# Windowed attention in an encoder block: the value products, normalisation and transposes of each item one step later in the written order

## The chip, the cores and the metric

The kernel runs on the 8 NeuronCores of one Trainium2 chip, each core doing an eighth of the sequence with no exchange between them. The metric is the device time of the slowest core, in microseconds (us).

## The reference

One layer of an encoder block over x of 16384 x 1024. A projection of the normed input feeds a bidirectional retention branch and a windowed attention branch; both are gated and merged, and an output projection adds to x. The change lies in the attention branch alone:

```python
aq = _rmsnorm(aq.reshape(B, S, 16, 64), q_norm_g)        # 16 query heads
ak = _rmsnorm(ak.reshape(B, S, 4, 64), k_norm_g)         # 4 key/value heads
...
# per block i of 128 queries, keys of blocks i-1, i, i+1
s = einsum(qi, ki) * scale + alibi;  s = where(valid, s, -inf)
m = maximum(max(s), sink);  p = exp(s - m)
denom = sum(p) + exp(sink - m)
o = einsum(p / denom, vi)
...
y_a = (silu(ag) * att) @ w_attn_o
merged = sigmoid(mr) * y_r + sigmoid(ma) * y_a
return x + merged @ w_out
```

## The kernel before, in words

The program is written out by hand, one instruction stream for each engine, with semaphores between them. A core owns 2048 tokens, 16 blocks of 128 queries. Long stages before the attention make the retention states, the retention output and the attention's queries and keys; they are not touched.

**The attention stage** is a loop over steps. `step_of(st)` (L304) splits step st into a query block qb = st // 6, a half of the heads p and a key block kb = st % 3. Three consecutive steps, of kb 0, 1 and 2, make an **item** k (128 queries, 8 heads), so there are NSTEP = 96 steps (L356) and 32 items; item k has steps 3k, 3k+1 and 3k+2. The loops of all engines run over NSTEP + 24 = 120 iterations. In this text S(n), V(n), G(n) and T(k) are four kinds of TensorE work:

- **S(n)**, `scores_att` (L1575, matmuls on L1586): the scores of step n, as two products of 128 x 512, u = 0 and 1, into two of the three PSUM banks 0 to 2 in turn. A bank may be written again once VectorE has read it: product v = 2n+u waits for `pt_done` >= v-2, so u = 1 of S(n) waits for the first half of the table product of step n-1.
- **V(n)**, `values_att` (L1589, matmuls on L1599): 8 small matmuls of the weights of step n with the values, adding up over an item's three steps in banks 3 and 4. There is one such pair of banks. So V(3k+3), the first of item k+1, waits until item k is normalised, by `e.wait_ge(nr_done, st // 3)` on L1596.
- **G(n)**, `gate_group_att` (L1611, matmuls in `chain`, L1243): from step 24 on, one dense product of 8 matmuls in each iteration, 96 in all. Their kinds go in groups of 24: 8 "g" (attention gate), then "m" (merge gate) and "y" (attention output projection), in the order of `DENSE` (L332). They need only the items of earlier blocks and fill the steps; after step 95 they run alone.
- **T(k)**, `att_transposes` (L1604, L1608): 4 transposes of the normalised item k. `item_of` (L362) says in which iteration it stands. It and the G products take their PSUM bank from a ring of three (`RING2`, L368; `ring2_bank`, L1557).

**The other engines.** ScalarE does `tanh_gate` (L822, for "g" and "m"), `exp_scores` (two exponentials, L801) of step st+2, and `attT_copy` (L828) of the transposed item. VectorE does `gate_product` (L1209 for "g", L1219 for "y"), `alibi_product` (two products with the bias table, L1172) of step st+2, and `normalise` (L1183, L1188, L1194), the sum with the sink, the reciprocal and the scaling. GpSimd multiplies each "g" gate into the transposed attention (L537), after `atc_done` >= 8*tb + 8, the copy of the last item of four blocks; VectorE's "g" product number c needs GpSimd's product c-2 done (L1207), as there are two gate buffers. The weights of step n lie in one of three pairs of buffers `PT`, free again after V(n-3).

Each engine works in written order. In iteration st, TensorE has

```python
gate_group_att(st_i)                # G(st)
if st_i + 2 < NSTEP:
    scores_att(st_i + 2)            # S(st+2)
if item_of(st_i) is not None:
    att_transposes(item_of(st_i))   # T(k) at st = 3k+4
if st_i < NSTEP:
    values_att(st_i)                # V(st)
```

and VectorE `gate_product(st)`, `alibi_product(st+2)` and, at st = 3k+2, `normalise(k)`.

After the loop comes the output projection, 32 dense chains with the residual added by VectorE (L1238) and stored by SyncE.

Of the kernel before, what the change touches and what calls it, by code (L numbers as in the profile page):

```python
# [18 lines left out]
NOWN = TOK // 128  # L19
# [83 lines left out]
def build():  # L103
# [22 lines left out]
    def A(off_kb, nbytes, dt, pat=None, **kw):  # L126
        off = int(off_kb * 1024)
        v = arena[:, off:off + nbytes].bitcast(dt)
        if pat is not None:
            v = v.rearrange(pat, **kw)  # L130
        return v
# [71 lines left out]
    st = A(47, 96, F32, "p (h s) -> p h s", h=4)  # L203
# [100 lines left out]
    def step_of(st):  # L304

        return st // 6, st % 6 // 3, st % 3
# [49 lines left out]
    NSTEP = 6 * NOWN  # L356

    def gate_of(st):
        g = st - 24
        return None if g < 0 else (g // 24,) + DENSE[g % 24]  # L360

    def item_of(st):  # L362

        k = (st - 4) // 3
        return k if st >= 4 and (st - 4) % 3 == 0 and k < 2 * NOWN else None


    RING2 = []  # L368
# [472 lines left out]
    def prog_dve(e):  # L841
# [319 lines left out]
        def alibi_product(st):  # L1161
            qb, p, kb = step_of(st)
            for u in range(2):
                v = 2 * st + u
                e.wait_ge(ex_done, v + 1)
                if v == 0:
                    e.wait_ge(et_done, 16)
                    e.wait_ge(kvx_done, 18)
                    e.wait_ge(qss_done, NOWN)
                if v >= 6:  # L1170
                    e.wait_ge(av_done, v // 2 - 2)
                e.tensor_tensor(out=PT[v % 6].rearrange("p (g t) -> p g t", g=4),  # L1172
                                in0=banks[v % 3].rearrange("p (g t) -> p g t", g=4),
                                in1=Etab[:, 8 * p + 4 * u:8 * p + 4 * u + 4, kb, :], op=ALU.mult).then_inc(pt_done, 1)

        def normalise(k):
            p = k % 2
            e.wait_ge(av_done, 3 * k + 3)
            if k == 0:
                e.wait_ge(es_done, 2)  # L1180
            if k >= 1:
                e.wait_ge(rec_done, k)
            e.tensor_tensor(out=den.rearrange("p (u g) -> p u g", u=2), in0=o_ps[:, :, :, 64],  # L1183
                            in1=esink[:, 8 * p:8 * p + 8].rearrange("p (u g) -> p u g", u=2), op=ALU.add).then_inc(den_done, 1)
            e.wait_ge(den_done, k + 1)
            if k >= 1:
                e.wait_ge(nr_done, k)
            e.reciprocal(out=rec, in_=den).then_inc(rec_done, 1)  # L1188
            e.wait_ge(rec_done, k + 1)
            if k == 0:  # L1190
                e.wait_ge(qtr_done, NOWN)
            if k >= 2:
                e.wait_ge(atr_done, k - 1)
            e.tensor_tensor(out=att_tok[k % 2].rearrange("p (g u d) -> p u g d", g=4, u=2), in0=o_ps[:, :, :, 0:64],  # L1194
                            in1=rec.rearrange("p (u g) -> p u g", u=2).unsqueeze(3).to_broadcast([128, 2, 4, 64]),
                            op=ALU.mult).then_inc(nr_done, 1)

        def gate_product(st):
            d = gate_of(st)
            if d is None or d[1] == "m":  # L1200
                return
            tb, kind, j = d
            c = 8 * tb + j
            if kind == "g":
                n = th_no("g", c)
                e.wait_ge(th_done, n + 1)
                if c >= 2:  # L1207
                    e.wait_ge(gt3_done, c - 1)
                e.scalar_tensor_tensor(out=gate[c % 2], in0=th[n % 2], scalar=1.0, in1=bank2("g", c), op0=ALU.add,  # L1209
                                       op1=ALU.mult).then_inc(gu_done, 1)  # L1210
            else:
                n = th_no("m", c)
                e.wait_ge(th_done, n + 1)
                e.wait_ge(y3_done, c + 1)
                if c == 0:
                    e.wait_ge(qtr_done, NOWN)
                if c >= 2:
                    e.wait_ge(mg3_done, c - 1)
                e.scalar_tensor_tensor(out=tmpm[c % 2], in0=th[n % 2], scalar=1.0, in1=bank2("y", c), op0=ALU.add,  # L1219
                                       op1=ALU.mult).then_inc(yu_done, 1)  # L1220
# [3 lines left out]
        for st_i in range(NSTEP + 24):  # L1224
            gate_product(st_i)
            if st_i + 2 < NSTEP:
                alibi_product(st_i + 2)
            if st_i < NSTEP and st_i % 3 == 2:
                normalise(st_i // 3)


        for i in range(NOWN):
# [7 lines left out]
    def prog_pe(e):  # L1240
        def chain(out, lhs, rhs, n=8):
            for k in range(n):
                ins = e.matmul(out, lhsT=lhs(k), rhs=rhs(k), start=(k == 0), stop=(k == n - 1))  # L1243
            return ins
# [312 lines left out]
        def ring2_bank(kind, c):  # L1557

            g = RPOS2[(kind, c)]
            if g >= 3:  # L1560
                k0, c0 = RING2[g - 3]
                if k0 == "g":
                    e.wait_ge(gu_done, c0 + 1)
                elif k0 == "m":
                    e.wait_ge(th_done, th_no("m", c0) + 1)
                elif k0 == "y":
                    e.wait_ge(yu_done, c0 + 1)
                else:
                    e.wait_ge(atc_done, c0 + 1)
            else:  # L1570
                e.wait_ge(qn_done, NOWN)
                e.wait_ge(qc_done, NOWN)
            return banks[5 + g % 3]

        def scores_att(st):  # L1575
            qb, p, kb = step_of(st)
            if st == 0:
                e.wait_ge(qn_done, NOWN)
                e.wait_ge(kc_done, 18)
                e.wait_ge(qc_done, NOWN)  # L1580
            for u in range(2):
                v = 2 * st + u
                if v >= 3:
                    e.wait_ge(pt_done, v - 2)
                hsl = slice(64 * u, 64 * (u + 1))
                e.matmul(banks[v % 3], lhsT=kTa[hsl, p, 128 * (qb + kb):128 * (qb + kb + 1)],  # L1586
                         rhs=qT[hsl, 4 * p:4 * p + 4, 128 * qb:128 * (qb + 1)], start=True, stop=True).then_inc(s_done, 1)

        def values_att(st):  # L1589
            qb, p, kb = step_of(st)  # L1590
            e.wait_ge(pt_done, 2 * st + 2)
            if st == 0:
                e.wait_ge(va_done, 18)
                e.wait_ge(vo_done, 3)
            if kb == 0 and st >= 3:
                e.wait_ge(nr_done, st // 3)  # L1596
            for g in range(4):
                for u in range(2):
                    ins = e.matmul(banks[3 + u][:, 65 * g:65 * (g + 1)], lhsT=PT[(2 * st + u) % 6][:, 128 * g:128 * (g + 1)],  # L1599
                                   rhs=v_att[:, qb + kb, 2 * p + u, :], start=(kb == 0 and g == 0), stop=(kb == 2),  # L1600
                                   skip_group_check=True)
            ins.then_inc(av_done, 1)
# [8 lines left out]
        def gate_group_att(st):  # L1611
            d = gate_of(st)
            if d is None:
                return
            tb, kind, j = d
            c = 8 * tb + j
            tsl = slice(512 * tb, 512 * (tb + 1))
            csl = slice(128 * j, 128 * (j + 1))
            bank = ring2_bank(kind, c)
            if kind == "g":  # L1620
                e.wait_ge(ld_wag, 16)
                chain(bank, lambda k: w_ag[:, k, csl], lambda k: hT_own[:, k, tsl]).then_inc(g3_done, 1)
            elif kind == "m":
                e.wait_ge(ld_wma, 16)
                chain(bank, lambda k: w_ma[:, k, csl], lambda k: hT_own[:, k, tsl]).then_inc(m3_done, 1)
            else:
                e.wait_ge(ld_wao, 16)
                e.wait_ge(gt3_done, 8 * tb + 8)
                chain(bank, lambda m: w_ao[:, m, csl], lambda m: qT[:, m, tsl]).then_inc(y3_done, 1)
# [2 lines left out]
        scores_att(1)  # L1632
        for st_i in range(NSTEP + 24):
            gate_group_att(st_i)
            if st_i + 2 < NSTEP:
                scores_att(st_i + 2)
            if item_of(st_i) is not None:
                att_transposes(item_of(st_i))
            if st_i < NSTEP:
                values_att(st_i)  # L1640


        e.wait_ge(ld_wo, 16)
# [76 lines left out]
```

## Time and profile before

| | |
|---|---|
| median of 3 runs | 1330.82 us (1330.75 to 1332.24) |
| the profiled execution's own time | 1330.64 us |
| its span, slowest core (core 3) | 1329.1 us; the eight cores 1322.8 to 1329.1 us |
| busy share of the span | TensorE 90%, VectorE 53%, ScalarE 46%, GpSimd 21% |
| mean granted TensorE clock | 0.960 to 0.965 on the cores |
| attention steps without G (0 to 23) | about 960 to 1012 us |
| attention steps with G (24 to 95) | about 1012 to 1227 us |
| G alone, then the output projection | about 1227 to 1269 us, then to the end |

The profile is of one execution, on the slowest core. A busy share counts the whole span, so it says little of a stage; the stage is read from the stream of instructions in order of time. "Idle before" in such a row is how long the engine had nothing to run, and what ended it. TensorE's matmuls are pipelined, so the starts are what is measured here, from one start to the next. DMA hardly moves anything between 990 and 1226 us, so no transfer enters.

### The profile page before, as it was taken

The numbers are of one execution on the slowest core, as the hardware profiler recorded it, in microseconds if no ns is written. First come the engines' busy times: TensorE is split into PE (matmuls) and PEld (weight loads), VectorE is DVE, ScalarE is ACT, GpSimd is POOL, SyncE is SP. The second block draws the span as 40 slices with busy tenths as digits, with TensorE's granted clock in tenths as the row PEclk, the third lists the DMA queues.
The fourth block names the chain that finished last, engine by engine and source line by source line (L and its number), as shares of the span: only waits on it lengthen the run. The fifth ranks groups of instructions, "written<-read, shape, count | busy, mean of one in ns | idle before, by whom it ended". The sixth has DMA issues, their size and how long they took to land.

```text
span 1329.1 us, 23343 instructions; the slowest of 8 cores (1322.8 to 1329.1 us)
## 1 busy us (share of the span) xinstructions
PE 1198.1 (90%) x7164; PEld 599.0 (45%) x7164; DVE 710.4 (53%) x1390; ACT 607.1 (46%) x1042; POOL 272.7 (21%) x266
## 2 busy tenths in 40 slices
PE   3899999999998998956999999889678888888998
PEld 2444444444444554544555654334333333334443
DVE  3555555556555523455455441467677666666233
ACT  5844444444443664634444533345555555554200
POOL 0000000000000112212232303246501222232410
PEclk9999999999999999968999999999857999999999
DMA  7776877777764428040000024020160000000853
GB/s 245 209 202 165 193 200 195 189 200 182 189 175 144 155 31 128 3 64 1 1 1 1 2 39 69 1 47 19 22 106 1 1 1 1 2 1 3 219 191 158
DMA packets 44118, 124.83 MB, mean 94 GB/s; under 512 B 4064, under 2 KB 6496, under 8 KB 44000
## 3 DMA queue, kind: packets, MB, share of 16 engines
q1 hardware_dynamic: 25248, 88.19, 19.8%
q0 software_dynamic: 18752, 35.16, 17.3%
q8 instruction: 63, 1.03, 0.3%
q14 instruction: 55, 0.45, 0.1%
HBM read 149.58 MB, written 8.39 MB: 119 GB/s over the span
## 4 chain that ended last, share of the span: by engine, by line
PE 74%; DVE 10%; issue 8%; ACT 5%; DMA 1%; DVEq 1%; POOL 1%; ACTq 0%; SPq 0%; POOLq 0%
PE ps_all L1243 37%; PE ps_all L1269 14%; PE ps_all L1257 12%; DVE arena L1172 2%; PE ps_all L1278 2%; PE ps_all L1599 2%; DVE arena L1194 2%; PE ps_all L1586 1%; ACT ps_all L801 1%; ACT arena L573 1%; DMA arena<-w_in 1%; DVE arena L1113 1%; DVE arena L1127 1%; ACT arena L769 1%; PE ps_all L1424 1%
## 5 line engine op out<-in xcount | busy, mean ns | idle before, releaser
L1243 PE MATMUL ps_all<-arena 128*128 128x512 bf16 (+1 forms) x2832 | 621.8, 372 | 1.6 <-DVE arena L1219 1.2
L1243 PEld LDWEIGHTS ps_all<-arena 128*128 128x128 bf16 x2832 | 270.3, 99 | 268.5 <-issue 4.6
L1269 PE MATMUL ps_all<-arena 128*128 128x512 bf16 x896 | 213.9, 382 | 5.2 <-DVE arena L918 2.8
L1257 PE MATMUL ps_all<-arena 128*128 128x512 bf16 x896 | 214.2, 383 | 0.0
L579 ACT ACTIVATE arena<-ps_all 128x1024 bf16<-128x1024 bf16 x64 | 65.5, 1024 | 202.0 <-PE ps_all L1278 201.1
L1172 DVE TENSOR_TENSOR arena<-ps_all,arena 128x512 bf16<-128x512 f32 x192 | 124.3, 685 | 44.8 <-ACT ps_all L801 44.3
L573 ACT ACTIVATE arena<-arena 128x1024 bf16<-128x1024 f32 x130 | 136.7, 1052 | 22.1 <-DVE arena L942 8.4
L1269 PEld LDWEIGHTS ps_all<-arena 128*128 128x128 bf16 x896 | 87.7, 98 | 113.6 <-issue 11.0
L801 ACT ACTIVATE ps_all<-ps_all 128x512 f32<-128x512 f32 x192 | 104.0, 578 | 54.3 <-PE ps_all L1586 53.4
L1257 PEld LDWEIGHTS ps_all<-arena 128*128 128x128 bf16 x896 | 85.8, 99 | 92.4 <-issue 2.9
L902 DVE TENSOR_TENSOR arena<-ps_all,arena 128x512 bf16<-128x512 f32 x112 | 77.2, 689 | 76.9 <-PE ps_all L1257 76.9
L430 POOL DMA_DIRECT2D arena<-xT x48 | 25.9, 539 | 371.3 <-PE ps_all L1257 371.3
L1599 PE MATMUL ps_all<-arena 128*128 128x65 bf16 x768 | 44.9, 207 | 41.9 <-DVE arena L1194 41.9
L822 ACT ACTIVATE arena<-ps_all 128x512 f32<-128x512 f32 x64 | 38.2, 597 | 95.9 <-PE ps_all L1243 95.9
L871 DVE CAST arena<-arena 128x1024 bf16<-128x1024 f32 x112 | 78.4, 700 | 5.0 <-PE ps_all L1269 4.8
L918 DVE SCALAR_TENSOR_TENSOR arena<-ps_all,arena 128x512 f32<-128x512 f32 x96 | 67.5, 746 | 17.0 <-PE ps_all L1269 17.0
L541 POOL TENSOR_TENSOR arena<-arena 128x512 bf16<-128x512 bf16 x32 | 36.9, 1152 | 128.2 <-DVE arena L1219 128.2
L1599 PEld LDWEIGHTS ps_all<-arena 128*128 128x128 bf16 x768 | 35.0, 106 | 61.6 <-issue 61.4
L1278 PE MATMUL ps_all<-arena 128*128 128x128 bf16 x512 | 40.3, 223 | 23.3 <-DVE arena L871 23.3
L537 POOL TENSOR_TENSOR arena<-arena 128x512 bf16<-128x512 bf16 x32 | 36.7, 1154 | 110.4 <-ACT arena L828 78.5
L1586 PE MATMUL ps_all<-arena 64*128 64x512 bf16 x192 | 53.2, 443 | 3.6 <-DVE arena L1172 1.4
L1278 PEld LDWEIGHTS ps_all<-arena 128*128 128x128 bf16 x512 | 34.6, 100 | 39.4 <-issue 26.0
(135 smaller groups left out, 1123.7 us busy)
## 6 DMA issues: line engine op xcount, KB each, us to landing
arena<-x SPq DMA_DIRECT2D x146, 512.0 KB, 5.0
arena<-xT POOLq DMA_DIRECT2D x48, 256.0 KB, 5.1
arena<-w_in POOLq DMA_DIRECT2D x5, 2048.0 KB, 17.5
out<-arena SPq DMA_DIRECT2D x16, 512.0 KB, 2.6
arena<-w_in POOLq DMA_DIRECT2D x8, 384.0 KB, 9.7
arena<-w_in SPq DMA_DIRECT2D x2, 1024.0 KB, 11.4
arena<-w_in POOLq DMA_DIRECT2D x2, 1024.0 KB, 10.4
arena<-w_ret_o POOLq DMA_DIRECT2D x1, 2048.0 KB, 17.1
```

The costliest lines, as they stand in the source:

```text
L573: e.activation(out=sqs, in_=xbuf[t % NX], func=AF.Square, accum_out=ss[:, c:c + 1]).then_inc(sq_done, 1)
L801: e.activation(out=banks[v % 3], in_=banks[v % 3], func=AF.Exp).then_inc(ex_done, 1)
L871: e.tensor_copy(out=xb[half_of(t)][:, t % NOWN, :], in_=xbuf[t % NX]).then_inc(cast_done, 1)
L902: e.tensor_tensor(out=kw[half_of(t)][:, t % NOWN, :].rearrange("p (h c) -> p h c", h=4), in0=banks[t % 2].rearrange("p (h c) -> p h c", h= ...
L918: ins = e.scalar_tensor_tensor(out=Jacc[:, d, kk, :], in0=src, scalar=m, in1=Jacc[:, d, kk, :], op0=ALU.mult, op1=ALU.add)
L1172: e.tensor_tensor(out=PT[v % 6].rearrange("p (g t) -> p g t", g=4), in0=banks[v % 3].rearrange("p (g t) -> p g t", g=4), in1=Etab[:, 8 * p ...
L1243: ins = e.matmul(out, lhsT=lhs(k), rhs=rhs(k), start=(k == 0), stop=(k == n - 1))
L1257: ins = e.matmul(banks[t % 2], lhsT=xT[t % NXT][:, k, :], rhs=wk_g[:, k, :], start=(k == 0), stop=(k == 7))
L1269: ins = e.matmul(banks[2 + c % 2], lhsT=xb[gi % 2][:, j, 128 * kk:128 * (kk + 1)], rhs=kw[gi % 2][:, j, :], start=(j == 0), stop=(j == NOW ...
L1278: ins = e.transpose(out=tp_bf[tr_no(t) % 2][:, k, :], in_=xb[half_of(t)][:, t % NOWN, 128 * k:128 * (k + 1)], identity=ident)
L1586: e.matmul(banks[v % 3], lhsT=kTa[hsl, p, 128 * (qb + kb):128 * (qb + kb + 1)], rhs=qT[hsl, 4 * p:4 * p + 4, 128 * qb:128 * (qb + 1)], sta ...
L1599: ins = e.matmul(banks[3 + u][:, 65 * g:65 * (g + 1)], lhsT=PT[(2 * st + u) % 6][:, 128 * g:128 * (g + 1)], rhs=v_att[:, qb + kb, 2 * p + ...
```

## The change

It moves four things by one iteration: V(st) becomes V(st-1) and stands ahead of S(st+2) in the iteration; `normalise(k)` moves from iteration 3k+2 to 3k+3 on VectorE, behind `alibi_product(3k+5)`; T(k) moves from iteration 3k+4 to 3k+5 on TensorE, and with it the copy on ScalarE, as both read `item_of`; and the transposes' places in the bank ring move, as `RING2` is built from `item_of`. Nothing is added or left out. S, G, the exponentials and the table products stay in their iterations. The waits inside the functions are as before.

```diff
--- before.py
+++ after.py
@@ -361,8 +361,8 @@
 
     def item_of(st):
 
-        k = (st - 4) // 3
-        return k if st >= 4 and (st - 4) % 3 == 0 and k < 2 * NOWN else None
+        k = (st - 5) // 3
+        return k if st >= 5 and (st - 5) % 3 == 0 and k < 2 * NOWN else None
 
 
     RING2 = []
@@ -1225,8 +1225,8 @@
             gate_product(st_i)
             if st_i + 2 < NSTEP:
                 alibi_product(st_i + 2)
-            if st_i < NSTEP and st_i % 3 == 2:
-                normalise(st_i // 3)
+            if 3 <= st_i <= NSTEP and st_i % 3 == 0:
+                normalise(st_i // 3 - 1)
 
 
         for i in range(NOWN):
@@ -1632,12 +1632,12 @@
         scores_att(1)
         for st_i in range(NSTEP + 24):
             gate_group_att(st_i)
+            if 1 <= st_i <= NSTEP:
+                values_att(st_i - 1)
             if st_i + 2 < NSTEP:
                 scores_att(st_i + 2)
             if item_of(st_i) is not None:
                 att_transposes(item_of(st_i))
-            if st_i < NSTEP:
-                values_att(st_i)
 
 
         e.wait_ge(ld_wo, 16)
```

## Rows read from the trace of the kernel before

**Rows 1.** The waits, whole span: who waited for whom, us in total, times, longest.

```profile
PE ps_all L1599 <- DVE arena L1194: 41.9, 30, 1.7
```

**Rows 2.** Windows of TensorE: stretch, us, busy (count), granted clock, DMA share, GB/s.

```profile
952.00:956.00 4.00, 0.61 (x8) 0.87 0.00 0
...
1004.00:1008.00 4.00, 3.26 (x22) 0.50 0.00 0
...
1024.00:1028.00 4.00, 2.46 (x20) 1.00 0.00 0
```

**Rows 3.** Timeline, steps without G: start, duration, engine, line [idle before <- releaser].

```profile
970.48 0.60 PE L1599 MATMUL ps_all<-arena 128*128 128x65 bf16 x8 [1.32 <-DVE arena L1194]
...
971.01 0.65 PE L1586 MATMUL ps_all<-arena 64*128 64x512 bf16 x2
...
971.60 0.61 PE L1608 MATMUL ps_all<-arena 128*128 128x128 bf16 x4
971.71 1.07 ACT L801 ACTIVATE ps_all<-ps_all 128x512 f32<-128x512 f32 x2 [1.88 <-PE ps_all L1586]
...
972.00 0.65 PE L1599 MATMUL ps_all<-arena 128*128 128x65 bf16 x8
972.47 1.29 DVE L1172 TENSOR_TENSOR arena<-ps_all,arena 128x512 bf16<-128x512 f32 x2 [0.94 <-ACT ps_all L801]
...
973.27 0.10 PEld L1586 LDWEIGHTS ps_all<-arena 64*128 64x128 bf16 x1 [0.60 <-issue]
```

**Rows 4.** Timeline, V(21), G(24) and V(24): from the first stretch into the second.

```profile
1008.82 0.60 PE L1599 MATMUL ps_all<-arena 128*128 128x65 bf16 x8 [1.43 <-DVE arena L1194]
...
1012.58 3.60 PE L1243 MATMUL ps_all<-arena 128*128 128x512 bf16 x8
...
1016.55 0.42 PE L1599 MATMUL ps_all<-arena 128*128 128x65 bf16 x8
```

**Rows 5.** Timeline, steps with G: one step and the wait that follows it.

```profile
1057.57 0.39 PE L1586 MATMUL ps_all<-arena 64*128 64x512 bf16 x2
...
1057.90 0.42 PE L1599 MATMUL ps_all<-arena 128*128 128x65 bf16 x8
1058.06 1.07 ACT L801 ACTIVATE ps_all<-ps_all 128x512 f32<-128x512 f32 x2 [0.81 <-PE ps_all L1586]
...
1058.16 1.89 PE L1243 MATMUL ps_all<-arena 128*128 128x512 bf16 x8
...
1058.81 1.29 DVE L1172 TENSOR_TENSOR arena<-ps_all,arena 128x512 bf16<-128x512 f32 x2 [0.31 <-ACT ps_all L801]
...
1059.98 0.39 PE L1586 MATMUL ps_all<-arena 64*128 64x512 bf16 x2
1060.01 0.16 DVE L1183 TENSOR_TENSOR arena<-ps_all,arena 128x8 f32<-128x8 f32 x1
1060.20 0.60 ACT L822 ACTIVATE arena<-ps_all 128x512 f32<-128x512 f32 x1 [1.07 <-PE ps_all L1243]
...
1061.56 0.41 PE L1599 MATMUL ps_all<-arena 128*128 128x65 bf16 x8 [1.19 <-DVE arena L1194]
```

**Rows 6.** Timeline, V(93), the last value products that wait for a normalisation.

```profile
1222.24 0.41 PE L1599 MATMUL ps_all<-arena 128*128 128x65 bf16 x8 [1.19 <-DVE arena L1194]
```

**Rows 7.** Timeline, start of a group of 24 G products: copy, GpSimd, gate product.

```profile
1020.33 0.60 ACT L828 ACTIVATE arena<-ps_all 128x512 bf16<-128x512 bf16 x1
1021.08 3.37 POOL L537 TENSOR_TENSOR arena<-arena 128x512 bf16<-128x512 bf16 x3 [63.24 <-ACT arena L828]
...
1022.33 0.69 DVE L1209 SCALAR_TENSOR_TENSOR arena<-arena,ps_all 128x512 bf16<-128x512 f32 x1 [0.89 <-POOL arena L537]
```

**Rows 8.** Timeline, after the last scores: G(96), G(97), T(31), then G alone.

```profile
1226.76 3.61 PE L1243 MATMUL ps_all<-arena 128*128 128x512 bf16 x16
...
1230.21 0.39 PE L1608 MATMUL ps_all<-arena 128*128 128x128 bf16 x4
...
1230.51 14.84 PE L1243 MATMUL ps_all<-arena 128*128 128x512 bf16 x68
```

## The prediction

> **What bounds the kernel now.** I first read the waits by total. TensorE's V products waited for VectorE's scaling (L1194) 30 times, 41.9 us in all [rows 1]: once for nearly each of the 31 item boundaries, about 1.4 us each. This is the wait on L1596, V(3k+3) after `normalise(k)`, and the largest wait of TensorE for another engine that the change touches. Next the windows: in the steps without G the granted clock is 0.50, the lower level (1.2 GHz), with TensorE busy 3.26 us of 4; in the steps with G it is 1.00 (2.4 GHz), though in one window that holds such a wait it is busy 2.46 us of 4. The clock had fallen where TensorE was nearly silent, 0.61 us of 4 [rows 2]. Then the timeline of each stretch, for what stands between two V(3k), V(3k+3). There the reader should look for two things: which piece of work releases each start, and what TensorE has to do meanwhile (the **cover**).
>
> **Steps without G.** Starts apart, at the half clock [rows 3]: V to S 0.53 us (970.48 to 971.01), S to the next piece 0.59, T to the next 0.40, S to its exponential 0.70, that to the table product 0.76, and first table product to the score product u = 1 of the next step 0.80 (972.47 to 973.27). From the other stretch: start of a pair of table products to VectorE's next instruction 1.20, so 0.60 for each, and start of `normalise` to the V that waits for it 1.55 [rows 5]. An item takes (1008.82 - 970.48) / 6 = 6.39 us [rows 3, 4]. As a test, the old order from these numbers, from V(3k+3) = 0: S(3k+6) 0.53, its table product 1.99, u = 1 of S(3k+7) 2.79, its exponential 3.49 and table product 4.25, `normalise(k+1)` 4.85, V(3k+6) 6.40. It agrees.
>
> **The change, V and normalise.** Without G the order of S and V on TensorE is the same before and after (V(n), S(n+3), V(n+1)): "V(st-1) ahead of S(st+2)" is "V(st) behind S(st+2)" seen from the next iteration. What changes is VectorE: `normalise(k)` now stands behind the table products of step 3k+5, not 3k+4. Those need S(3k+5), which TensorE runs just ahead of V(3k+3), and V(3k+3) needs `normalise(k)`. Behind the waiting V(3k+3) are queued S(3k+6), and for that ScalarE's exponentials and VectorE's table products: at each item the whole pipeline drains. New order, from V(3k+3) = 0: S(3k+6) 0.53, V(3k+4) 1.12, S(3k+7) 1.65 with its u = 1 at 2.79 as before, T(k) 3.38, V(3k+5) 3.78, S(3k+8) 4.31, exponential 5.01, table products 5.77, `normalise(k+1)` 6.97, V(3k+6) 8.52. That is 2.13 us more than 6.39; for the 7 intervals that end with V(3) to V(21), **+14.9 us**. Moving T(k) costs 0.4 us of this path and adds no work; its ScalarE copy lies in a gap.
>
> **The passage to G.** V(21) to V(24) took 7.73 us, and G(24) to V(24), with a score between, 3.97 [rows 4]. New: T(6) at 3.38, G(24) 3.78, V(23) at 3.78 + 3.97 - 0.33 = 7.42, S(26) 7.95, then exponential 0.49, table products 0.75, `normalise` 1.20, V(24) 1.55 later [rows 5]: 11.9, with G(25) already done. **+4.2 us**.
>
> **Steps with G.** Starts apart at full clock [rows 5]: S to V 0.33, V to G 0.26, G to S 1.82, a step 2.41. A G alone is 1.73 (1226.76 to 1230.21 for two), and a T adds 0.30 [rows 8]. The chain from a score to the V behind `normalise` is 0.49 + 0.75 + 1.20 + 1.55 = 3.99. Before, it began at S(3k+4) (1057.57 to 1061.56) and was covered by S, V, G, S = 0.33 + 0.26 + 1.82 + 0.33 = 2.74. Now it begins at S(3k+5), and only that S and G(3k+4) stand ahead of V(3k+3): 0.33 + 1.73 = 2.06, a wait of 1.93. The tanh that could come between is no hindrance now: it starts 0.22 after its G ends (1060.20 against 1059.98), and the V between G and S lets it finish. An item is 3 x 2.41 + 0.30 + 1.93 = 9.46 us. Before, the 23 intervals from V(24) to V(93) took (1222.24 - 1016.55) / 23 = 8.94 [rows 4, 6], some with tanh or gate products in the chain. 23 x 0.52 = **+12.0 us**. The row of V directly ahead of S is missing at full clock. Its bounds are 0.26 (V to G) and 0.53 (V to S at half clock); I take the step's sum as unchanged, that is 0.35, since G to S is 0.09 above G alone, which is nearer the low end. Three in an item, 23 items: -6 to +12 us.
>
> **T and the "g" products.** At the start of a group GpSimd's first product waits for the copy of T(k), k = 7, 15, 23 (31 in the tail), and VectorE's third gate product, in iteration 3k+5, waits for GpSimd. Copy to GpSimd is 0.75, and that to the gate product 1.25 [rows 7]. T(k) and its copy were in iteration 3k+4; now both are in 3k+5 itself, the copy behind the exponentials of S(3k+7). From V(3k+3) = 0: S(3k+7) 2.76, exponentials 3.25 (after the tanh) to 4.33, copy 4.33, GpSimd 5.08, gate product 6.33, table products of 3k+7 at 6.93, u = 1 of S(3k+8) at 7.73 in place of 5.4, then behind the next gate product the table products 8.73, `normalise` 9.93, V(3k+6) 11.48: 2.0 over 9.46. Queued behind that gate product are VectorE's table products and so the scores. Three groups: **+6.0 us**, between 0 (if the copy comes early) and 8.7 (its whole delay). The bank ring costs nothing: G(3k+7) needs the bank of G(3k+5), read long before; that cover would fail only if the gate product came 1 us later still.
>
> **The tail.** After V(93), one G fewer is left: G(95) 0.26, V(94) 1.99, T(30), G(96) 2.55, V(95) 4.28, G(97), G(98) 6.27, T(31) 8.00, G(99) 8.30, against 1230.51 + 1.73 - 1222.24 = 10.0 [rows 6, 8]: -1.7. Then the copy of T(31) (0.82 later, behind a tanh), GpSimd 0.75, gate product 1.25, and its end 0.80 later hold G(100): 11.6 in place of 10.0, +1.6. Together **-0.1 us**. SyncE's loads of x and GpSimd's load of `w_out` are issued as far behind V(95) and G(103) as before, and are hidden by the G products that run alone.
>
> **Sum:** 14.9 + 4.2 + 12.0 + 6.0 - 0.1 = 37.0. On the profiled execution's 1330.64 us that is 1367.6; the median is 1330.82, so 1367 for the median too.
>
> **A rule on the clock.** In the new order TensorE would wait 1.9 us in each item, and about 2.3 and 1.7 us in the item of a group's start, with G products between; [rows 2] show full clock through windows with the old wait, and a fall only near silence. The Trainium skill ("TensorE: Matmul & The Clock Gate", section "HAM oscillation — how this bites in real kernels") says that idle gaps between bursts of matmuls put the array back to its half clock, again and again. By that the sum would be that of the last rival below; by the rows it stays as it is.
>
> **The rivals.**
> - **The wait is hidden (faster).** V(3k+2) and V(3k+3) are moved behind a G, and TensorE would do them while it otherwise waits. If `normalise(k)` were over when V(3k+3) is reached, the 41.9 us of [rows 1] would go: 1289 us. It decides at a chain of 2.06 us or less from S(3k+5); the rows make it 3.99. Only a VectorE that took `normalise` ahead of the table products would do it, and it runs in written order. Chance 0.05.
> - **A mere relabelling (no change).** The order of V and S is only turned, chain and cover both move, and the time is 1331. For it: without G TensorE's order is indeed the same. Against it: the place of `normalise` on VectorE. Chance 0.04.
> - **Only the steps with G lose.** If the drain without G were filled by S(3k+8) sooner than I work out, the first term goes: 1367.6 - 14.9 = 1353. Chance 0.05.
> - **The clock falls.** An item at half clock has 3 x 1.73 us more of G and about 1.4 more of S and V, less the wait that these cover: +5. At three group starts, 1382; in all 23 items, 1480. Chance 0.03.
> - **The forecast**, 1367: 0.83.
>
> **How the numbers follow.** Every case but two is slower: 0.91. About 0.2% (2.7 us) is what a measurement of this kernel can tell from no change. The range goes from the third rival, 1352, to the forecast's upper bound of V to S, 1380, and leaves out the two rivals that aren't slower and the clock.
>
> **What would show it.** Right: TensorE's wait for L1194 grows to some 1.9 us with G; items of 8.5 us without G and 9.4 with it; three longer items with VectorE's L1209 waiting for GpSimd; a stop of 1.6 us at G(100). Wrong: `normalise` done ahead of its V; items without G of 6.4 us; a granted clock of 0.5 after G(25); the copy ahead of the exponentials; a loss after 1230 us.

## The result: 1378.1 us, slower by 3.6%

The changed kernel takes 1378.11 us (median of 4, 1377.18 to 1379.18), the kernel before 1330.78: a ratio of 1.0356, 95% interval 1.0343 to 1.0370. The profiled execution took 1378.4 us. The forecast was 1367 in a range of 1352 to 1380; the sum of its steps was 37 us, measured were 47.3. Some executions of a kernel are some per cent slower, with the cores of one die at a lower granted clock; all times and ratios here are of the others (the 12.7 us that an expectation below gives for T alone counts two of the slower ones, and is 11.8 without them).

The first line of the profile's page, then the waits (who waited for whom, us, times, longest), to be set beside [rows 1]:

```profile
span 1376.9 us, 23343 instructions; the slowest of 8 cores (1370.9 to 1376.9 us)
```

```profile
ACT ps_all L801 <- PE ps_all L1586: 117.6, 66, 4.0
...
PE ps_all L1599 <- DVE arena L1194: 67.4, 31, 4.0
...
PE ps_all L1586 <- DVE arena L1172: 11.2, 11, 1.9
```

TensorE's wait for `normalise` is 67.4 us in place of 41.9, 31 times. Behind the waiting V stand the next scores, so ScalarE waits too: 117.6 us, where it waited 53.4 before. That is the same loss seen from another engine, and is not added to it. The busy times of TensorE, from the page of the kernel before and of this one, have the rest:

```profile
PE 1198.1 (90%) x7164; PEld 599.0 (45%) x7164; DVE 710.4 (53%) x1390; ACT 607.1 (46%) x1042; POOL 272.7 (21%) x266
```

```profile
PE 1210.9 (88%) x7164; PEld 608.7 (44%) x7164; DVE 711.1 (52%) x1390; ACT 609.8 (44%) x1042; POOL 272.5 (20%) x266
```

The span grew by 47.8 us. TensorE's wait for `normalise` is 25.5 of them, its score products wait 9.8 more for table products (11.2 where it was 1.4), and a G waits 1.6 for a gate product. It is also busy 12.8 us more with the same 7164 matmuls, so some of them ran slower. Together that is 49.7; the rest of its idle time is a little less than before.

**Steps without G**, one item in the timeline (start, duration, engine, line [idle before <- releaser]), beside [rows 3]:

```profile
1005.44 0.60 PE L1599 MATMUL ps_all<-arena 128*128 128x65 bf16 x8 [3.60 <-DVE arena L1194]
...
1005.98 0.61 PE L1586 MATMUL ps_all<-arena 64*128 64x512 bf16 x2
...
1008.24 0.10 PEld L1586 LDWEIGHTS ps_all<-arena 64*128 64x128 bf16 x1 [1.07 <-issue]
...
1008.78 0.61 PE L1608 MATMUL ps_all<-arena 128*128 128x128 bf16 x4
...
1009.18 0.65 PE L1599 MATMUL ps_all<-arena 128*128 128x65 bf16 x8
...
1009.76 0.60 PE L1586 MATMUL ps_all<-arena 64*128 64x512 bf16 x2
...
1010.46 1.07 ACT L801 ACTIVATE ps_all<-ps_all 128x512 f32<-128x512 f32 x2 [0.33 <-PE ps_all L1586]
...
1011.22 1.29 DVE L1172 TENSOR_TENSOR arena<-ps_all,arena 128x512 bf16<-128x512 f32 x2 [0.83 <-ACT ps_all L801]
1012.42 0.16 DVE L1183 TENSOR_TENSOR arena<-ps_all,arena 128x8 f32<-128x8 f32 x1
...
1013.96 0.60 PE L1599 MATMUL ps_all<-arena 128*128 128x65 bf16 x8 [3.60 <-DVE arena L1194]
```

The reader should follow the releases: V 1005.44, S(3k+6) 0.54 later, u = 1 of S(3k+7) held until 1008.24, T, V, S(3k+8) at 1009.76, its exponential 0.70, table product 0.76, `normalise` 1.20 and V 1.54 later: 8.52 us, with TensorE idle for the last 3.60. That is the chain of the forecast, piece by piece, and the last four of the seven items take it. The first three take 8.05, 8.45 and 8.89.

**Steps with G**, one item, beside [rows 5]:

```profile
1066.04 0.41 PE L1599 MATMUL ps_all<-arena 128*128 128x65 bf16 x8 [1.76 <-DVE arena L1194]
...
1066.70 1.90 PE L1243 MATMUL ps_all<-arena 128*128 128x512 bf16 x8
...
1071.41 0.39 PE L1586 MATMUL ps_all<-arena 64*128 64x512 bf16 x2
...
1071.74 1.90 PE L1243 MATMUL ps_all<-arena 128*128 128x512 bf16 x8
1071.90 1.07 ACT L801 ACTIVATE ps_all<-ps_all 128x512 f32<-128x512 f32 x2 [1.05 <-PE ps_all L1586]
...
1072.65 1.29 DVE L1172 TENSOR_TENSOR arena<-ps_all,arena 128x512 bf16<-128x512 f32 x2 [0.50 <-ACT ps_all L801]
...
1073.86 0.16 DVE L1183 TENSOR_TENSOR arena<-ps_all,arena 128x8 f32<-128x8 f32 x1
...
1075.40 0.41 PE L1599 MATMUL ps_all<-arena 128*128 128x65 bf16 x8 [1.76 <-DVE arena L1194]
```

From S(3k+5) (1071.41) to V(3k+3) (1075.40) it is 3.99 us, with one G in between, and a wait of 1.76. (The forecast's 1.93 is the same wait counted from the start-to-start time of a G, 1.73; the row counts it from the end of the G, 1.90 after its start.) The item is 9.36 us (1066.04 to 1075.40). The next one is 10.91, with the same wait:

```profile
1076.06 2.94 PE L1243 MATMUL ps_all<-arena 128*128 128x512 bf16 x8
...
1080.26 1.89 PE L1243 MATMUL ps_all<-arena 128*128 128x512 bf16 x8
...
1086.31 0.41 PE L1599 MATMUL ps_all<-arena 128*128 128x65 bf16 x8 [1.76 <-DVE arena L1194]
```

Here the first G behind the wait, at 1076.06, takes 2.94 us for its eight matmuls where the others take 1.9. The windows of three items, one without G and those two (us, busy, granted clock, DMA share, GB/s), beside [rows 2]:

```profile
1005.44:1013.96 8.52, 4.33 (x34) 0.50 0.01 2
1066.04:1075.40 9.36, 7.60 (x59) 1.00 0.01 3
1075.40:1086.31 10.91, 9.15 (x58) 0.84 0.00 0
```

So the granted clock fell to the lower level for part of the item, 0.84 on the mean, and the item was 1.55 us longer. Of the 23 items from V(24) to V(93) on this core, 8 stand at 0.84 or 0.85, and 7 on each of the seven other cores. The waits just ahead of the 8 items are 1.76 us in four of them and 1.86, 2.05, 2.11 and 2.38 us in the others; eleven items behind waits of 1.76 or 1.86 us kept full clock. On every core of this kernel the falls in these items began in the last 0.3 us of a wait or at most 1.6 us behind it. Before, all 23 were at 1.00, behind waits of 1.19 to 1.67 us but for the first, which waited for nothing.

**A group's start**, beside [rows 7]: copy, GpSimd, gate product, and the score product that was held.

```profile
1038.22 0.61 ACT L828 ACTIVATE arena<-ps_all 128x512 bf16<-128x512 bf16 x1
...
1038.98 3.37 POOL L537 TENSOR_TENSOR arena<-arena 128x512 bf16<-128x512 bf16 x3 [82.25 <-ACT arena L828]
...
1040.23 0.69 DVE L1209 SCALAR_TENSOR_TENSOR arena<-arena,ps_all 128x512 bf16<-128x512 f32 x1 [3.36 <-POOL arena L537]
...
1041.66 0.37 PE L1586 MATMUL ps_all<-arena 64*128 64x512 bf16 x1 [1.88 <-DVE arena L1172]
```

These three items take 11.34 to 11.37 us. In the one shown the clock fell as well, behind the held score product (0.88 on the mean), and it cost nothing: the V at its end then waited 0.42 us, where it waits 1.50 in the two others. **In the tail**, beside [rows 8], G(100) waits 1.55 us for VectorE's gate product:

```profile
1281.76 18.50 PE L1243 MATMUL ps_all<-arena 128*128 128x512 bf16 x85 [1.55 <-DVE arena L1209]
```

Where the 47.8 us of span went, from the starts of V on the slowest core of each execution:

| stretch | before | after | more | forecast |
|---|---|---|---|---|
| up to V(0) | 964.12 | 963.02 | -1.1 | 0 |
| V(0) to V(21) | 44.70 | 59.46 | +14.8 | +14.9 |
| V(21) to V(24) | 7.73 | 11.52 | +3.8 | +4.2 |
| V(24) to V(93), 23 items | 205.69 | 236.06 | +30.4 | +18.0 |
| V(93) to the end | 106.86 | 106.84 | 0.0 | -0.1 |

One row is far off, by 12.4 us: 8 falls of the clock at about 1.57 us are 12.6. The slowest cores are not quite like the others here. On the seven others of the changed kernel V(24) to V(93) takes 234.1 to 234.3 us, with 7 falls, and V(21) to V(24) 12.28, where it took 7.2 to 7.3 us before on six of the eight cores; there the passage costs 5.0 us, 0.8 more than forecast.

### The profile page after: what moved, and what is told of

Same layout as the page of the kernel before. It is cut to its first block, busy times and chain, and to the rows that moved or that the text cites. A ratio compares the mean times of both kernels' runs of the same rounds, so it can differ in the third digit from the quotient of the medians.

```text
span 1376.9 us, 23343 instructions; the slowest of 8 cores (1370.9 to 1376.9 us)
## 1 busy us (share of the span) xinstructions
PE 1210.9 (88%) x7164; PEld 608.7 (44%) x7164; DVE 711.1 (52%) x1390; ACT 609.8 (44%) x1042; POOL 272.5 (20%) x266
## 4 chain that ended last, share of the span: by engine, by line
PE 75%; DVE 10%; issue 7%; ACT 5%; DMA 1%; DVEq 1%; POOL 0%; SPq 0%; ACTq 0%; POOLq 0%
PE ps_all L1243 37%; PE ps_all L1269 13%; PE ps_all L1257 12%; DVE arena L1172 3%; PE ps_all L1586 3%; PE ps_all L1599 2%; PE ps_all L1278 2%; DVE arena L1194 2%; ACT ps_all L801 1%; ACT arena L573 1%; DMA arena<-x 1%; PE ps_all L1608 1%; DVE arena L1113 1%; DVE arena L1127 1%; ACT arena L769 1%
## 5 line engine op out<-in xcount | busy, mean ns | idle before, releaser
L1243 PE MATMUL ps_all<-arena 128*128 128x512 bf16 (+1 forms) x2832 | 633.8, 377 | 3.1 <-DVE arena L1209 1.6
L1243 PEld LDWEIGHTS ps_all<-arena 128*128 128x128 bf16 x2832 | 272.6, 99 | 286.9 <-issue 28.6
L801 ACT ACTIVATE ps_all<-ps_all 128x512 f32<-128x512 f32 x192 | 104.0, 580 | 117.9 <-PE ps_all L1586 117.6
L1269 PEld LDWEIGHTS ps_all<-arena 128*128 128x128 bf16 x896 | 87.7, 98 | 113.6 <-issue 11.0
L1257 PEld LDWEIGHTS ps_all<-arena 128*128 128x128 bf16 x896 | 85.7, 99 | 92.5 <-issue 3.1
L1599 PE MATMUL ps_all<-arena 128*128 128x65 bf16 x768 | 46.0, 209 | 67.4 <-DVE arena L1194 67.4
L1599 PEld LDWEIGHTS ps_all<-arena 128*128 128x128 bf16 x768 | 39.4, 108 | 100.2 <-issue 90.2
L1586 PE MATMUL ps_all<-arena 64*128 64x512 bf16 x192 | 52.0, 456 | 12.6 <-DVE arena L1172 11.2
L1278 PEld LDWEIGHTS ps_all<-arena 128*128 128x128 bf16 x512 | 34.6, 100 | 38.5 <-issue 25.1
## 6 DMA issues: line engine op xcount, KB each, us to landing
arena<-w_in POOLq DMA_DIRECT2D x2, 1024.0 KB, 11.2
```

The costliest lines, as they stand in the source:

```text
L801: e.activation(out=banks[v % 3], in_=banks[v % 3], func=AF.Exp).then_inc(ex_done, 1)
L1257: ins = e.matmul(banks[t % 2], lhsT=xT[t % NXT][:, k, :], rhs=wk_g[:, k, :], start=(k == 0), stop=(k == 7))
L1269: ins = e.matmul(banks[2 + c % 2], lhsT=xb[gi % 2][:, j, 128 * kk:128 * (kk + 1)], rhs=kw[gi % 2][:, j, :], start=(j == 0), stop=(j == NOW ...
L1278: ins = e.transpose(out=tp_bf[tr_no(t) % 2][:, k, :], in_=xb[half_of(t)][:, t % NOWN, 128 * k:128 * (k + 1)], identity=ident)
```

## The experiments

Two theories. **A**: what costs is `normalise`'s place on VectorE, behind the table products of step 3k+5; V's place gains, T's costs a little; and the 10 us that the sum missed are the half clock that the longer waits bring. **B**: what costs is V (or T) being late. Each kernel is the one before unless said otherwise, and each ratio is against the kernel before on the same chip. The experiments ran on three chips, on which the kernel before took 1330.1 to 1330.7 us.

### V alone

```diff
             gate_group_att(st_i)
+            if 1 <= st_i <= NSTEP:
+                values_att(st_i - 1)
             if st_i + 2 < NSTEP:
                 scores_att(st_i + 2)
             if item_of(st_i) is not None:
                 att_transposes(item_of(st_i))
-            if st_i < NSTEP:
-                values_att(st_i)
```

> Kernel before, with only V moved: V(st-1) ahead of S(st+2); normalise and T stay. Theory A (the place of normalise on VectorE costs): without G nothing changes, 6.4 us an item. With G, normalise(k) still follows the table products of step 3k+4 but V(3k+3) now stands a G later; normalise is over 2.0 us after V(3k+2), and V(3k+3) is reached 2.4 us after it, so the wait goes: items of 7.5 us in place of 8.94, 23 x 1.4 = 32 us less, about 1298 us. Theory B (V behind G costs, as S and the exponentials are late): slower than before, 1345 us or more.

Measured: 1306.2 us, ratio 0.9815 (0.9802 to 0.9829). Theory B falls for V: moving it is a gain of 24.5 us, and this kernel is the fastest of the study. Without G the items stay at 6.40. With G they take 180.74 / 23 = 7.86, against 8.94, and no V waits for `normalise` there: the 9.9 us of this wait that are left lie in the items without G. The forecast 7.5 was missed: some items take 7.44, most 8.0 to 8.1. The timeline of one of 8.0:

```profile
1097.37 0.68 DVE L1209 SCALAR_TENSOR_TENSOR arena<-arena,ps_all 128x512 bf16<-128x512 f32 x1
...
1097.96 1.28 DVE L1172 TENSOR_TENSOR arena<-ps_all,arena 128x512 bf16<-128x512 f32 x2
...
1098.79 0.37 PE L1586 MATMUL ps_all<-arena 64*128 64x512 bf16 x1 [0.20 <-DVE arena L1172]
```

`normalise` and the gate product stand ahead of the table products of step 3k+5, which so start at 1097.96, and u = 1 of S(3k+6) waits for the first of them: it starts 0.58 us behind u = 0 (1098.21), and T 0.31 behind it, where the two score products together take 0.32 when nothing holds them. That is the 0.57 us between the two kinds of item.

### normalise alone

```diff
-            if st_i < NSTEP and st_i % 3 == 2:
-                normalise(st_i // 3)
+            if 3 <= st_i <= NSTEP and st_i % 3 == 0:
+                normalise(st_i // 3 - 1)
```

> Kernel before, with only normalise(k) moved behind the table products of step 3k+5; V and T stay. Theory A: without G items of 8.1 us in place of 6.39 (+12 for 7); with G the chain of 3.99 us from S(3k+5) has only that S as its cover, a wait of 3.66 us, items of 11.2 (+52 for 23), the passage +3: 1398 us if the clock stays up, up to 1435 if each item loses 1.6 us to the half clock. Theory B: near 1331, as the value products are where they were.

Measured: 1454.27 us, ratio 1.0928 (1.0908 to 1.0948), +123.6 us. The items without G take 8.09. With G most take 13.4 to 14.2, and the windows of one of them and of the only one at full clock show why they are longer than 11.2:

```profile
1085.72:1099.49 13.77, 9.94 (x58) 0.75 0.00 0
...
1195.22:1206.62 11.40, 7.56 (x59) 1.00 0.00 0
```

The place of `normalise` alone makes the loss, and more of it than the whole change does. Even theory A's upper end, 1435, was too low: I had priced a fall of the clock at 1.6 us an item, from the changed kernel, and it was about 2.1 here: the 23 items take 13.54 us on the mean, against 11.40 at full clock. The waits of V are 3.6 to 4.5 us, and a fall came in 22 of the 23 items on every core.

### T alone

```diff
-        k = (st - 4) // 3
-        return k if st >= 4 and (st - 4) % 3 == 0 and k < 2 * NOWN else None
+        k = (st - 5) // 3
+        return k if st >= 5 and (st - 5) % 3 == 0 and k < 2 * NOWN else None
```

> Kernel before, with only T(k) and its copy moved to iteration 3k+5. Theory A: the items without G stay at 6.4 us; the three group starts lose 2.6 us each to the gate product that waits for GpSimd, and G(100) in the tail 1.6: about 1340 us. Theory B: the late transposes are a main cost, so 1345 us or more.

Measured: 1342.5 us, ratio 1.0087 (1.0071 to 1.0102), +11.8 us where 9.4 were expected; the 1345 or more of theory B did not come. A group's start in the timeline:

```profile
1025.10 3.37 POOL L537 TENSOR_TENSOR arena<-arena 128x512 bf16<-128x512 bf16 x3 [66.07 <-ACT arena L828]
...
1026.35 0.69 DVE L1209 SCALAR_TENSOR_TENSOR arena<-arena,ps_all 128x512 bf16<-128x512 f32 x1 [3.30 <-POOL arena L537]
...
1027.78 0.55 PE L1586 MATMUL ps_all<-arena 64*128 64x512 bf16 x1 [2.12 <-DVE arena L1172]
```

The gate product waits for GpSimd, and u = 1 of S(3k+8) 2.12 us for what is queued behind it. The three items are 11.5 us, +2.4 each where 2.6 were worked out. But the item behind each of them takes 11.1 to 11.36 in place of 9.0, with a granted clock of 0.76 to 0.78: the clock fell just behind the held score product. Most other items are about 0.23 us shorter than before, which I hadn't expected. The rows fit a simple reason: T(k) now stands behind S(3k+7), so it lies inside the chain from that score to V(3k+6) and its 0.23 us are cover; the wait there is 0.96 where it was 1.19. No run tests this apart.

### The changed kernel with filled waits

```diff
+                if st >= 24:
+                    nb = ring2_bank(gate_of(st + 2)[1], 8 * gate_of(st + 2)[0] + gate_of(st + 2)[2])
+                    for _ in range(6):
+                        e.matmul(nb, lhsT=ident, rhs=hT_own[:, 0, 0:512], start=True, stop=True)
                 e.wait_ge(nr_done, st // 3)
```

> The changed kernel, with six throwaway matmuls of 128x512 (1.3 us at full clock) ahead of each V(3k+3) wait from step 24 on, into the ring's next bank, which the next G overwrites. They lie inside the wait of 1.8 us. Theory A (the sum missed 10 us because TensorE's waits let the clock fall in about 8 of the items with G): the clock stays at 1.00 there, items stay at 9.36, and the time falls by about 12 us to 1366. Rival (the longer items come from the order itself or from another engine, and the clock row is a side effect): 1378 as in the changed kernel, or more by what the fillers take.

Measured: 1368.4 us, ratio 1.0288 (1.0272 to 1.0304): 144 matmuls more, and 9.7 us less than the changed kernel. Two rows, the fillers and the V behind them, which still waits; then the windows of a plain item and of one at a group's start:

```profile
1054.40 1.46 PE L1599 MATMUL ps_all<-arena 128*128 128x512 bf16 x6
...
1056.43 0.41 PE L1603 MATMUL ps_all<-arena 128*128 128x65 bf16 x8 [0.57 <-DVE arena L1194]
```

```profile
1084.53:1093.90 9.37, 8.85 (x64) 1.00 0.01 2
1112.72:1125.33 12.61, 10.68 (x63) 0.86 0.01 2
```

Of the 20 plain items 17 take 9.36 to 9.47 us, and all have a granted clock of 1.00, with the same chain of waits. The one fall left, 0.86, is at a group's start, behind the held score product, whose wait of 1.88 us has no filler. V(24) to V(93) is 224.4 us in place of 236.1 (234.1 to 234.3 on the seven other cores), where the forecast has 205.7 + 18.0 = 223.7. So the falls come from TensorE's idle waits, and they are what the sum missed there. Why about a third of the waits brought a fall and the others none, no run here shows.

### normalise alone, with filled waits

The same edit on the kernel with only `normalise` moved, with 14 matmuls and the bank of G(st + 1).

> The kernel with only normalise moved, with fourteen throwaway matmuls of 128x512 (3.0 us at full clock) ahead of each V(3k+3) wait from step 24 on, into the ring's next bank. There the items with G took 13.7 us at a granted clock of about 0.75, where the chain of waits gives 11.2 at full clock. Theory A (the rest, 2.5 us an item, is the half clock that the wait brings): clock 1.00, items 11.2, about 1400 us, 54 less with the same waits and more work. Rival (the rest is a longer wait, whatever the clock): items stay at 13.7 and the time at 1454 or above.

Measured: 1406.8 us, ratio 1.0581 (1.0564 to 1.0599), 47.5 us less than without the 336 extra matmuls (14 in each of 24 items). Items take 11.2 to 11.95 us, and:

```profile
1085.00:1096.00 11.00, 10.30 (x72) 1.00 0.00 0
```

The mean of 23 is 11.41, 0.2 over the worked chain and as long as the one item at full clock without fillers (11.40). The pair of kernels shows the two parts of `normalise`'s price apart: 76 us of order, 47 of clock.

### V and T, with normalise back

The changed kernel with the two lines of `normalise` as before.

> The changed kernel with only normalise put back to the end of iteration 3k+2 on VectorE; V and T stay moved. Theory A (the place of normalise costs, V's place gains, T's place costs a little): V alone measured 1306 and T alone added 12.7 to the kernel before, so about 1319 us, 59 below the changed kernel; items without G back to 6.4. Rival (the three moves only work together, or T's place is what makes V late): little below 1378.

Measured: 1313.7 us, ratio 0.9877 (0.9862 to 0.9892). Undoing that one edit takes 64 us off the changed kernel and makes it faster than the one before. T's place costs about 8 us over V alone, by the two ratios. It costs less than over the kernel before, where the clock fell at each group's start; in this profile no item's clock fell.

### The changed kernel with T back

The changed kernel with the two lines of `item_of` as before.

> The changed kernel with only T(k) and its copy put back to iteration 3k+4. Theory A: items without G 8.1 in place of 8.52 (-3 for 7), the three group starts back to 9.4 (-6), G(100) not held (-1.6): 1378 less 10.6, about 1367 us, with the half clock still in some items. Rival (with normalise so late, T's place no longer matters): 1376 to 1379.

Measured: 1374.55 us, ratio 1.0336 (1.0321 to 1.0352): 3.6 us less than the changed kernel, or 2.7 by the two ratios, whose intervals overlap, and not 10.6. By the total alone the rival can't be told from theory A. The rows can: the items without G (8.09) and the group starts (9.45 to 9.48 us) came as theory A has them. What took it back: 11 items at a clock of 0.84 or 0.85 in place of 8, at 1.57 us 4.7 us, and a tail from V(93) of 106.5 us, 1.3 longer than one G fewer gives. In that tail the last transposes come before their normalisation is done, and wait:

```profile
1274.23 0.38 PE L1608 MATMUL ps_all<-arena 128*128 128x128 bf16 x4 [1.09 <-DVE arena L1194]
```

Where clocks fall, one wait less elsewhere can move the falls.

### Two attempts to gain more

On top of V alone: in iterations 3k the gate product behind the table products,

```diff
-            gate_product(st_i)
+            if st_i % 3 != 0 or st_i + 2 >= NSTEP:
+                gate_product(st_i)
             if st_i + 2 < NSTEP:
                 alibi_product(st_i + 2)
+                if st_i % 3 == 0:
+                    gate_product(st_i)
```

> V moved as in the run with V alone, and in iterations 3k VectorE's gate product stands behind the table products. In the run with V alone items alternate between 7.44 and 8.0 us: theory A puts the 0.56 down to normalise and the gate product both ahead of the table products of step 3k+5, which hold u = 1 of S(3k+6). With the gate product behind them all items are 7.5: 23 x 0.4 = 8 us less than 1306, about 1298. Rival (the 0.56 is from ScalarE's order, tanh ahead of the exponentials): 1306 as before.

Measured: 1309.3 us, ratio 0.9848 (0.9828 to 0.9868), no better than 1306. The hold of the score product is gone, but the longer items are now 8.16 to 8.4 us. The timeline has the new wait:

```profile
1034.50 1.27 DVE L1209 SCALAR_TENSOR_TENSOR arena<-arena,ps_all 128x512 bf16<-128x512 f32 x2
...
1035.42 1.89 PE L1246 MATMUL ps_all<-arena 128*128 128x512 bf16 x8 [0.57 <-DVE arena L1209]
```

G(3k+5) needs the ring's bank that the late gate product of G(3k+3) reads, as T(k) stands between them: 0.57 us. The wait moved from S to G. The second, on top of that, for the steps without G:

```diff
+            if st_i < 22 and st_i % 3 == 2:
+                normalise(st_i // 3)
             if st_i + 2 < NSTEP:
                 alibi_product(st_i + 2)
...
-            if st_i < NSTEP and st_i % 3 == 2:
+            if 22 <= st_i < NSTEP and st_i % 3 == 2:
                 normalise(st_i // 3)
```

> As the kernel with the gate product behind, and for the items without G normalise(k) stands ahead of the table products of step 3k+4. Theory A: V(3k+3) then waits only from V(3k+2) on, items of 5.9 us in place of 6.4: 3 us less than that kernel, about 1295. Rival (the table products that are delayed give it back): the same as that kernel.

Measured: 1312.23 us, ratio 0.9868 (0.9853 to 0.9883). Items without G take 6.82 us, not 5.9: the rival holds, and more than holds. The table products that `normalise` passes start late, and the next scores wait 1.79 us for them:

```profile
982.16 0.17 DVE L1183 TENSOR_TENSOR arena<-ps_all,arena 128x8 f32<-128x8 f32 x1 [0.86 <-PE ps_all L1604]
...
983.48 1.88 DVE L1172 TENSOR_TENSOR arena<-ps_all,arena 128x512 bf16<-128x512 f32 x3
...
984.31 0.58 PE L1591 MATMUL ps_all<-arena 64*128 64x512 bf16 x1 [1.79 <-DVE arena L1172]
```

## Why the prediction was right, and where it was wrong

- **The place of `normalise`**, the forecast's mechanism: right. V and T both moved and it put back, the loss is a gain; it alone moved, the loss is 123.6 us.
- **Steps without G**: 8.52 us worked out, 8.52 measured; +14.9 forecast, +14.8 measured, with first items of 8.05, 8.45 and 8.89 that nearly cancel.
- **The passage**: +4.2 forecast, +3.8 measured between the slowest cores, +5.0 between most of the others.
- **Steps with G**: 9.46 worked out. Most items at full clock take 9.36 to 9.5 (two take 9.64 and 9.71); the difference is T, priced at 0.30 from the tail, which takes 0.23 here. V directly ahead of S took 0.34 (1075.40 to 1075.74), against 0.35, a guess between 0.26 and 0.53 that proved good.
- **T and the "g" products**: 11.48 worked out, 11.34 to 11.37 measured.
- **The tail**: -0.1 forecast, 0.0 measured, with G(100) held 1.55 us of the 1.6.
- **The clock: wrong.** The step that failed is "by the rows it stays as it is". I read from [rows 2] that full clock had lasted through waits of about 1.5 us and fallen near silence, and took the same for 1.9. In the changed kernel it fell behind 8 of the 23 waits of the items with G, nearly all of which are 1.5 to 2.4 us, and with waits of 3.6 us and more (`normalise` alone) in 22 of 23 items. A sign that the prediction itself had named for being wrong, a granted clock of 0.5 after G(25), so came, for parts of items. The rival was there, with a chance of 0.03 and a price of 5 us an item; it came in part, in 8 items at 1.6 us, since the clock was back by the item's second G (1080.26). It is nearly all of the missed 10 us, as the filled waits show: with one fall left, the same order takes 1368.4, where the sum gave 1367.6. The rule of the Trainium skill ("TensorE: Matmul & The Clock Gate", section "HAM oscillation — how this bites in real kernels"), that idle gaps between bursts of matmuls put the array back to its half clock again and again, agrees with the trace in kind, though here 8 of the 23 gaps did so and not each; I should have given it more than 0.03.
- **The range held by luck.** 1378 lies 2 us inside the upper bound of 1380. That bound was there for V directly ahead of S, which took next to nothing of it; the range had left the clock out by name.
- **The rivals.** The hidden wait was half of the truth: V's move does hide it (1306), but only with `normalise` in its old place. The relabelling and "only the steps with G lose" fell with the first stretch's +14.8.

The three moves made alone are V -24.5, T +11.8, `normalise` +123.6 us. Their sum is 110.9, and made together they cost 47.3. V's move puts a G between S(3k+5) and V(3k+3), which is cover that `normalise` alone lacks, and with it fewer falls of the clock.

## What to carry to other kernels

When a consumer and its producer are both moved one step in written orders, the gap between them doesn't stay: draw the chain from the release to the waiting instruction and the work that its engine has meanwhile, for each queue, before and after. Here moving V alone was worth -1.8%, V and T -1.2%, and with `normalise` moved too it was +3.6%; so try the moves one at a time. And price a longer wait of TensorE with the clock at both levels: in the kernel before, waits of up to 1.67 us had cost no clock, and in the changed one, with waits of 1.76 and more in most items, a third of the items took 1.6 us more.

## What the runs showed that I had not expected

At the time of the forecast I had not expected that extra matmuls can make a kernel faster. 144 throwaway matmuls in the waits took 9.7 us off, and 336 took 47.5 off. The V behind them is released no sooner than without them; what changed is the granted clock, which stood at 1.00 in 22 of the 23 items with the first and in all 23 with the second.
